# Prompt attention of a hybrid encoder: three branch stages of single heads become one stage of head pairs with rounded scores

## The chip, the cores and the metric

One core of a Trainium2 chip. The metric is the device time in microseconds of one launch, which holds both layers; lower is better. The kernel before was run three times.

## What is computed

Two layers, each on 1024 prompt tokens and 128 tokens of eight running streams. A layer projects x to 8 heads of three attention branches and to gates, attends, and merges the branches:

```python
# per branch, prompt part: q, k, v of shape (1024, 8 heads, 64), k and q of c have 96 columns
s = q k^T (+ F[t] - F[s] in branch a);  s = where(mask, s, -inf);  o = softmax(s) v
# a: causal.  b: own chunk of 64 and the two before, two key heads for eight, and a learned
#    sink per head in the maximum and in the sum.  c: causal by chunks of 64
branch_n = W_n(o_n * silu(gate_n));  m = sum_n sigmoid(g_n) * branch_n;  x = LayerNorm(alpha x + m W_o)
```

Matrices are float32. Where the kernel multiplies with TensorE's rounded type float32r, it splits both factors into a rounded part and the rest (hi, lo) and adds hi*hi + hi*lo + lo*hi.

## The kernel before

A layer is a loop body over stages: projections (L240), forget sums, latent keys, `prompt_attention` three times, for the branches a, b and c (L2085), the streams' attention (L1193), the up projection and the output projection. Each stage ends with a barrier of all engines (`Phase.end`, L123). x is kept in SBUF transposed and split, `xh` and `xl`, until the prompt attention ends.

`prompt_attention` handles one branch. Four head pairs; the first three are a hardware loop, the last is written out. A pair has 16 subblocks, numbered n: head u = n // 8, query tile a = n % 8, so the two heads come one after the other. Query tile a has a + 1 key tiles of 128 in branches a and c, and at most two in b. A subblock goes through these parts:

- **prep** (L982, L1075): load q and k of the next head row-wise, turn four tiles at a time on TensorE into a bank of `tr`, copy the bank to `qt` or `kt`. ACT copies q's two banks, DVE k's two. For a, q and k have two further columns (ones and F), made by DVE (`extra`), so the matmul adds F[t] - F[s]; for b one further row and one further key column hold the sink.
- **score** (L999): float32 matmuls into one of two pairs of banks of `ss`, in columns of up to 512; in b a one-column matmul for the sink (L1005); then a bfloat16 matmul adds the mask (L1012). DVE takes the maximum (L1133), ACT the exps with their sum (L1091).
- **turn** (L1022): transposes of the exps, groups of up to four tiles into the two banks of `tr`; ACT copies the first of two groups, DVE the last (L1128), and takes the reciprocal.
- **pv** (L1038): the turned exps are the stationary operand (128 columns), v the moving one (64 columns). DVE multiplies by the reciprocal and by silu(gate) (L1172).
- **fill** (L1048): one token tile of 256 columns of the gates' projection, 24 float32r matmuls of 256 columns into `gacc`; ACT takes the tanh (L1105); SP stores three tiles in one DMA.

The order of these parts is a list that every engine follows. Subblock n gives turn(n), score(n+2), then fill if n is in [0, 1, 2, 6, 7, 8, 9, 14, 15], then prep if n is 2 to 5 or 10 to 13, then pv(n). The two banks of `tr` are used in turn by prep and by the turns' groups; TensorE waits before a group until the bank's group two before has been taken (`tr_taken`). The gate weights of a pair are loaded by one DMA into `graw` and split by GpSimd (L968, L970) into one of two halves of `gwh` and `gwl` (`2 * KT`), one pair ahead; for the first pair ACT and DVE split.

Of the kernel before, what the change touches and what calls it, by code (L numbers as in the profile page):

```python
# [763 lines left out]
def prompt_attention(nc, C, T, S, l, kind):  # L764
# [5 lines left out]

    ph = Phase(nc, f"att_{kind}")
    W = {"a": HD, "b": HD, "c": DC}[kind]
    X = {"a": 2, "b": 1, "c": 0}[kind]
    E = W + X
    SINK = kind == "b"
    q = ph.sb("q", [P, 2, PT, E])
    k = ph.sb("k", [P, 2, PT, E])
    v = ph.sb("v", [P, 2, PT, HD])  # L780
    sg = ph.sb("sg", [P, 2, PT, HD])
    qt = ph.sb("qt", [E, 2, SEQ])
    kt = ph.sb("kt", [E, 2, SEQ + 2])
    p = ph.sb("p", [P, 2, SEQ + 2])
    pt = ph.sb("pt", [P, 2, SEQ])
    o = ph.sb("o", [P, 2, PT, HD])
    stat = ph.sb("stat", [P, 2, 4])
    sinks = ph.sb("sinks", [E, H])
    ss = ph.ps("ss", [P, 2, 1024])
    tr = ph.ps("tr", [P, 2, 512])  # L790
    oo = ph.ps("oo", [P, 512])
# [4 lines left out]
    gwl = ph.sb("gwl", [P, 2 * KT, GW], F32R)  # L796
    gout = ph.sb("gout", [P, NT, GW])
    gacc = ph.ps("gacc", [P, 512])
    gw_loaded, gw_hi, gw_lo = ph.sem("gw_loaded"), ph.sem("gw_hi"), ph.sem("gw_lo")
    g_made, g_taken, g_stored = ph.sem("g_made"), ph.sem("g_taken"), ph.ring("g_stored", 3)  # L800
    const_ready, chain = ph.sem("const_ready"), ph.sem("chain")
    sinks_loaded = ph.sem("sinks_loaded")
    qk_loaded, v_loaded, sg_loaded = (ph.ring(n, 2) for n in ("qk_loaded", "v_loaded", "sg_loaded"))
    extra_ready = ph.sem("extra_ready")
    tr_made = ph.sem("tr_made")
    tr_taken = ph.ring("tr_taken", 2)
    s_made, max_ready, exp_ready = ph.sem("s_made"), ph.sem("max_ready"), ph.sem("exp_ready")
    pv_made, o_ready = ph.sem("pv_made"), ph.sem("o_ready")
    o_stored = ph.ring("o_stored", 2)
    branch = "abc".index(kind)  # L810
    mask = C[f"mask_{kind}"]

    def tiles(a):

        return range(max(a - 1, 0), a + 1) if kind == "b" else range(a + 1)

    def groups(a):
        n = len(tiles(a))
        return [list(range(n))[g:g + 4] for g in range(0, n, 4)]

    K = 2 * PT
    fills = [0, 1, 2, 6, 7, 8, 9, 14, 15]
    preps = {2: (1, 0), 3: (1, 1), 4: (1, 2), 5: (1, 3), 10: (2, 0), 11: (2, 1), 12: (2, 2), 13: (2, 3)}
    assert len(fills) == NT
    order = []
    for n in range(K):  # L830
        order += [("turn", n), ("score", n + 2)]
        if n in fills:
            order.append(("fill", fills.index(n)))
        if n in preps:
            order.append(("prep", preps[n]))
        order.append(("pv", n))

    order_last = [(what, n) for what, n in order
                  if not (what == "prep" and n[0] == 2) and not (what == "score" and n >= K)]

    def numbering(order):

        at, n = {}, 0
        for what, m in order:
            size = len(groups(m % PT)) if what == "turn" else int(what == "prep")
            at[what, m] = list(range(n, n + size))
            n += size
        return at, n

    steps, n_groups = numbering(order)  # L850
    steps_last, _ = numbering(order_last)
    assert n_groups % 2 == 0

    def group(i, n):


        return 4 + n_groups * i + n

    def taken_wait(eng, i, n, extra):


        eng.wait_ge(tr_taken[n % 2], 2 + (n_groups // 2) * i + n // 2 + extra)

    def columns(a):
        return len(tiles(a)) * P

    if kind == "a":
        ksrc = [T["p_a_k"][l, 0], T["p_a_v"][l, 0]]
        ksrc = [x.rearrange("(t p) h d -> p t (h d)", p=P) for x in ksrc]
    elif kind == "b":  # L870
        ksrc = [S[x][0:SEQ].rearrange("(t p) c -> p t c", p=P) for x in ("kb", "vb")]
    else:
        ksrc = [S[x][0:SEQ].rearrange("(t p) c -> p t c", p=P) for x in ("kc", "vc")]
    qsrc = S["q" + kind][0:SEQ].rearrange("(t p) c -> p t c", p=P)
    gsrc = S[f"sg{branch}"][0:SEQ].rearrange("(t p) c -> p t c", p=P)
    odst = S[f"br{branch}"][0:SEQ].rearrange("(t p) c -> p t c", p=P)

    with nc.Block() as block:
        @block.sync
        def _(sp):  # L880
            def columns_of(pair, u):

                h = 2 * pair + u
                if kind != "b":
                    return h * W, h * HD
                kv = pair // 2 if isinstance(pair, int) else nc.s_assert_within(
                    pair >> 1, 0, KVB - 1, skip_runtime_bounds_check_because="pair is below H // 2")
                return kv * HD, kv * HD

            def load_qk(pair, u):  # L890
                h = 2 * pair + u
                sp.dma_start(q[:, u, :, 0:W], qsrc[:, :, ds(h * W, W)]).then_inc(qk_loaded[u], 16)
                sp.dma_start(k[:, u, :, 0:W], ksrc[0][:, :, ds(columns_of(pair, u)[0], W)]).then_inc(qk_loaded[u], 16)

            def load_v(pair, u):
                h = 2 * pair + u
                sp.dma_start(v[:, u], ksrc[1][:, :, ds(columns_of(pair, u)[1], HD)]).then_inc(v_loaded[u], 16)
                sp.dma_start(sg[:, u], gsrc[:, :, ds(h * HD, HD)]).then_inc(sg_loaded[u], 16)

            def store(pair, u):  # L900
                sp.wait_ge(o_ready, K * pair + PT * (u + 1))
                sp.dma_start(odst[:, :, ds((2 * pair + u) * HD, HD)], o[:, u]).then_inc(o_stored[u], 16)

            if SINK:
                sp.dma_start(sinks[HD:HD + 1, :], T["sinks"][ds(l, 1), :]).then_inc(sinks_loaded, 16)
            wsrc = T["w_in"].rearrange("l (k p) n -> l p k n", p=P)

            def load_gate(pair):
                col = O_GATE + D * branch + GW * pair
                sp.dma_start(graw[:], wsrc[l, :, :, ds(col, GW)]).then_inc(gw_loaded, 16)  # L910

            def store_gate(pair, part):

                ts = slice(part * NT // 3, (part + 1) * NT // 3)
                sp.wait_ge(g_taken, 1 + NT * pair + ts.stop)
                sp.dma_start(S["gates"].rearrange("(t p) c -> p t c", p=P)
                             [:, ts, ds(D * branch + GW * pair, GW)], gout[:, ts, :]).then_inc(g_stored[part], 16)
# [63 lines left out]
        def _(pe):  # L981
# [81 lines left out]
            for g in range(4):  # L1063
                prep(0, 0, g, None)
# [1054 lines left out]
```

## Time and profile before

| | us |
|---|---|
| median of 3 runs | 3792.36 (3791.45 to 3795.2) |
| the profiled execution's own time | 3789.74 |
| its span | 3788.1 |
| prompt attention, layer 0: from the end of the last matmul before it to that of branch c | 832.2 |
| TensorE's busy time in the whole span | 3390.3 |
| VectorE (DVE), ScalarE (ACT), GpSimd (POOL) busy | 1411.7, 885.1, 125.5 |

Times in the profile are counted from the span's start. PE is TensorE's matmul row, PEld its weight loads, SP the queue that issues most DMAs. A matmul's row duration includes its way through the array, which overlaps the next matmul; the distance between starts is what it costs in a dense stream. A plain float32 matmul appears as two matmuls (two passes), a float32r one as one; both are listed as f32. PEclk is the share of TensorE's full clock that was granted.

### The profile page before, as it was taken

To read this page: it belongs to the slowest core of one execution; us is meant where nothing else is said; L and a number is where in the kernel's file an instruction comes from. 1 tells how busy PE (TensorE), PEld (TensorE's weight loads), DVE (VectorE), ACT (ScalarE), POOL (GpSimd) and SP (SyncE) were. 2 spreads that over 40 slices of the span, in tenths; PEclk is the share of its full clock that TensorE was granted. 3 is DMA by queue.
4 is the path that set the end of the run, shared out by engine and by line. 5 is a ranking of instruction groups with operands and counts; after the bars stand their busy time and mean duration, and the time that the engine had idled before them with its cause. 6 is when DMAs were issued, how large, how long until landed. Compare 5 with 4: busy or idle time off the path is not lost. (4 is left out here: it accounts for less than half of the span.)

```text
span 3788.1 us, 54850 instructions
## 1 busy us (share of the span) xinstructions
PE 3390.3 (89%) x20866; PEld 2834.0 (75%) x20866; DVE 1411.7 (37%) x3261; ACT 885.1 (23%) x1982; POOL 125.5 (3%) x64
## 2 busy tenths in 40 slices
PE   0999978998998997989969999789989999978988
PEld 0888865887997885667758888568879878855877
DVE  5114233333343332354631233334333333323556
ACT  1221212332222332220221112123322233322110
POOL 0000000100100000000000000000000001000000
PEclk9999988999999998989979999889999989988999
DMA  5322225221433225753442222342233243186533
GB/s 194 106 89 94 77 89 160 62 64 39 108 76 98 59 72 142 244 220 126 144 153 92 88 91 67 120 123 64 64 74 91 60 98 87 37 231 212 218 129 107
DMA packets 485460, 423.06 MB, mean 112 GB/s; under 512 B 300452, under 2 KB 394532, under 8 KB 482916
## 3 DMA queue, kind: packets, MB, share of 16 engines
q1 hardware_dynamic: 451444, 381.06, 33.7%
q10 hardware_dynamic: 33840, 39.66, 3.2%
q8 instruction: 110, 1.80, 0.2%
q14 instruction: 66, 0.54, 0.0%
HBM read 295.36 MB, written 127.64 MB: 112 GB/s over the span
## 5 line engine op out<-in xcount | busy, mean ns | idle before, releaser
L351 PE MATMUL proj_acc<-proj_wh,keep_xh 128*128 128x512 f32 (+1 forms) x1296 | 502.1, 387 | 12.5 <-DVE proj_wl L326 12.5
L352 PE MATMUL proj_acc<-proj_wl,keep_xh 128*128 128x512 f32 (+1 forms) x1296 | 500.8, 386 | 0.0
L353 PE MATMUL proj_acc<-proj_wh,keep_xl 128*128 128x512 f32 (+1 forms) x1296 | 500.7, 386 | 0.0
L351 PEld LDWEIGHTS proj_acc<-proj_wh,keep_xh 128*128 128x128 f32 x1296 | 244.5, 189 | 58.4 <-DVE proj_wl L326 13.3
L352 PEld LDWEIGHTS proj_acc<-proj_wl,keep_xh 128*128 128x128 f32 x1296 | 244.6, 189 | 45.7
L353 PEld LDWEIGHTS proj_acc<-proj_wh,keep_xl 128*128 128x128 f32 x1296 | 244.4, 189 | 45.7
L1820 PE MATMUL up_acc<-up_wh,up_bh 128*128 128x512 f32 x432 | 173.1, 401 | 12.8 <-DVE up_wl L1864 12.8
L326 DVE TENSOR_TENSOR proj_wl<-proj_raw,proj_wh 128x512 fp32r<-128x512 f32 (+1 forms) x144 | 96.1, 676 | 210.6 <-ACT proj_wh L321 210.6
L1056 PE MATMUL att_c_gacc<-att_c_gwh,keep_xh 128*128 (+1 forms) x576 | 170.7, 296 | 2.9 <-DVE att_c_gwl L1185 2.9
L1056 PE MATMUL att_b_gacc<-att_b_gwh,keep_xh 128*128 (+1 forms) x576 | 170.7, 296 | 2.3 <-DVE att_b_gwl L1185 2.3
L1056 PE MATMUL att_a_gacc<-att_a_gwh,keep_xh 128*128 (+1 forms) x576 | 169.9, 295 | 1.9 <-DVE att_a_gwl L1185 1.9
L1821 PE MATMUL up_acc<-up_wl,up_bh 128*128 128x512 f32 x432 | 170.4, 394 | 0.0
L1822 PE MATMUL up_acc<-up_wh,up_bl 128*128 128x512 f32 x432 | 170.2, 394 | 0.0
L1057 PE MATMUL att_c_gacc<-att_c_gwl,keep_xh 128*128 (+1 forms) x576 | 164.7, 286 | 0.0
L1057 PE MATMUL att_b_gacc<-att_b_gwl,keep_xh 128*128 (+1 forms) x576 | 164.6, 286 | 0.0
L1058 PE MATMUL att_c_gacc<-att_c_gwh,keep_xl 128*128 (+1 forms) x576 | 164.6, 286 | 0.0
L1058 PE MATMUL att_b_gacc<-att_b_gwh,keep_xl 128*128 (+1 forms) x576 | 164.5, 286 | 0.0
L1057 PE MATMUL att_a_gacc<-att_a_gwl,keep_xh 128*128 (+1 forms) x576 | 163.9, 285 | 0.0
L1058 PE MATMUL att_a_gacc<-att_a_gwh,keep_xl 128*128 (+1 forms) x576 | 163.6, 284 | 0.0
L1091 ACT ACTIVATE att_a_p<-att_a_ss,att_a_stat 128x128 f32<-128x128 f32 (+7 forms) x128 | 95.1, 743 | 255.5 <-DVE att_a_stat L1133 255.4
L1091 ACT ACTIVATE att_c_p<-att_c_ss,att_c_stat 128x128 f32<-128x128 f32 (+7 forms) x128 | 95.1, 743 | 252.9 <-DVE att_c_stat L1133 252.9
L1009 PE MATMUL att_a_ss<-att_a_kt,att_a_qt 66*128 66x512 f32 (+3 forms) x384 | 148.3, 495 | 1.7 <-DVE att_a_kt L1128 1.7
(338 smaller groups left out, 6803.6 us busy)
## 6 DMA issues: line engine op xcount, KB each, us to landing
up_gates<-scratch_gates SPq DMA_DIRECT2D x18, 1536.0 KB, 8.3
proj_raw<-in_w_in SPq DMA_DIRECT2D x48, 512.0 KB, 3.8
str_ka<-in_cache_a_kT SPq DMA_DIRECT2D x16, 1024.0 KB, 9.0
str_va<-in_cache_a_v SPq DMA_DIRECT2D x16, 1024.0 KB, 5.3
scratch_sg<-proj_out SPq DMA_DIRECT2D x54, 256.0 KB, 2.1
up_br<-scratch_br SPq DMA_DIRECT2D x54, 256.0 KB, 8.2
scratch_gates<-att_a_gout SPq DMA_DIRECT2D x24, 384.0 KB, 2.6
scratch_gates<-att_b_gout SPq DMA_DIRECT2D x24, 384.0 KB, 2.7
```

The lines of the kernel that those rows point to most:

```text
L326: nc.vector.tensor_tensor(wl[:, u, kt, 0:w], raw[:, kt // 2, kt % 2, 0:w], wh[:, u, kt, 0:w].bitcast(F32), ALU.subtract).then_inc(w_ready[ ...
L351: nc.tensor.matmul(bank, hi, wh[:, u, kt, 0:w], start=kt == 0, stop=False)
L352: nc.tensor.matmul(bank, hi, wl[:, u, kt, 0:w], start=False, stop=False)
L353: mm = nc.tensor.matmul(bank, lo, wh[:, u, kt, 0:w], start=False, stop=kt == KT - 1)
L1009: nc.tensor.matmul(ss[:, s, c:c + cw], lhs, kt[:, u, first + c:first + c + cw], start=True, stop=not last)
L1056: nc.tensor.matmul(gacc[:, 0:GW], hi, wh, start=kt_ == 0, stop=False)
L1057: nc.tensor.matmul(gacc[:, 0:GW], hi, wl, start=False, stop=False)
L1058: mm = nc.tensor.matmul(gacc[:, 0:GW], lo, wh, start=False, stop=kt_ == KT - 1)
L1091: nc.scalar.activation(p[:, s, 0:w], ss[:, s, 0:w], ACT.Exp, bias=stat[:, s, 0:1], accum_out=stat[:, s, 1:2]).then_inc(exp_ready, 1)
L1820: nc.tensor.matmul(acc[:, a, :], bh[:, u, k, :], wh[:, k, cols], start=k == 4 * n, stop=False)
L1821: nc.tensor.matmul(acc[:, a, :], bh[:, u, k, :], wl[:, k, cols], start=False, stop=False)
L1822: mm = nc.tensor.matmul(acc[:, a, :], bl[:, u, k, :], wh[:, k, cols], start=False, stop=k == 4 * n + 3)
```

## The change

One call of `prompt_attention` per layer handles all three branches. Its 12 units (branch, pair) are written out in full; there is no hardware loop and no barrier between branches. A unit again has 16 subblocks, now numbered m: query tile a = m // 2, head u = m % 2, so the two heads go in step.

- Scores: the turned q and k are kept as hi and lo in float32r. For each bank of a prep ACT writes hi and then DVE writes lo, and only then is the bank free. A score is three float32r matmuls. The rows are 65, 64 and 96 for a, b and c (`ROWS`). In a only -F[s] is added. In b the sink is copied by DVE into a column of `ss` before the maximum; the keys are prepared once per pair.
- Values: v is the stationary operand, 64 columns, and the turned exps the moving one, 128 columns. Head 0 writes partitions 0 to 63 of `oo` and head 1 partitions 64 to 127 (`tile_position`). The result is transposed: DVE copies it to `ot`, TensorE turns it back once per pair and query tile (`back`), DVE multiplies each half.
- Fills: the same 108 per layer, now at m in [2, 3, 4, 5, 6, 8, 10, 12, 13]. GpSimd splits all gate weights in two halves into one buffer; `graw` holds half of the weights, `gout` three token tiles, and each tile is stored by its own DMA.
- q and k are loaded one at a time into two row buffers (`row`); v and silu(gate) per pair, two units ahead.

The diff cut to its core:

```diff
+UNITS = [(kind, pair) for kind in "abc" for pair in range(H // 2)]
+SUBS = 2 * PT
+ROWS = {"a": HD + 1, "b": HD, "c": DC}
+def preparations(n):
+    kind = UNITS[n][0]
+    return [(x, u, half) for u in range(2) for x in "qk" for half in range(2) if not (kind == "b" and x == "k" and u)]
+def attention_order():
+    order = [("prep", 0, *what) for what in preparations(0)] + [("score", 0, 0), ("score", 0, 1)]
+    fills = [2, 3, 4, 5, 6, 8, 10, 12, 13]
+    for n in range(len(UNITS)):
+        ahead = preparations(n + 1) if n + 1 < len(UNITS) else []
+        for m in range(SUBS):
+            order.append(("turn", n, m))
+            if m + 2 < SUBS:
+                order.append(("score", n, m + 2))
+            elif n + 1 < len(UNITS):
+                order.append(("score", n + 1, m + 2 - SUBS))
+            if m % 2 == 0 and m:
+                order.append(("back", n, m // 2 - 1))
+            elif m == 0 and n:
+                order.append(("back", n - 1, PT - 1))
+            if m in fills:
+                order.append(("fill", n, fills.index(m)))
+            if ahead and m >= 3 and m != 5:
+                order.append(("prep", n + 1, *ahead.pop(0)))
+            if m % 2:
+                order.append(("value", n, m // 2))
...
-    graw = ph.sb("graw", [P, KT, GW])
-    gwh = ph.sb("gwh", [P, 2 * KT, GW], F32R)
-    gout = ph.sb("gout", [P, NT, GW])
+    graw, gout = ph.sb("graw", [P, KT // 2, GW]), ph.sb("gout", [P, 3, GW])
+    gwh, gwl = ph.sb("gwh", [P, KT, GW], F32R), ph.sb("gwl", [P, KT, GW], F32R)
...
+            def load_gate(n, half):
+                if 2 * n + half:
+                    sp.wait_ge(gw_lo, 2 * n + half)
...
+                    if t == 0 and n + 1 < len(UNITS):
+                        load_gate(n + 1, 0)
+                    if t == NT - 1 and n + 1 < len(UNITS):
+                        load_gate(n + 1, 1)
...
+            for n in range(len(UNITS)):
+                for half in range(2):
+                    k = slice(4 * half, 4 * half + 4)
+                    pool.wait_ge(gw_loaded, 16 * (2 * n + half + 1))
+                    if n:
+                        pool.wait_ge(g_made, NT * n)
+                    nc.gpsimd.tensor_copy(gwh[:, k], graw[:]).then_inc(gw_hi, 1)
...
+                    nc.tensor.matmul(bank, hi, khi, start=True, stop=False)
+                    nc.tensor.matmul(bank, hi, klo, start=False, stop=False)
+                    nc.tensor.matmul(bank, lo, khi, start=False, stop=c + cw < w)
...
+                        half = slice(u * HD, u * HD + HD)
+                        mm = nc.tensor.matmul(oo[half, 0:P], v[:, n % 2, t, slice(0, HD) if kind == "b" else half],
+                                              pt[:, u, j * P:(j + 1) * P], start=j == 0, stop=j == len(tiles) - 1,
+                                              skip_group_check=True, tile_position=(0, u * HD))
...
+            def back(n, a):
+                g = groups["back", n, a][0]
+                pe.wait_ge(ot_ready, PT * n + a + 1)
+                bank_free(pe, g)
+                nc.tensor.transpose(tr[:, g % 2, 0:P], ot[:, a % 2, :], C["ident"][:]).then_inc(tr_made, 1)
...
+                act.wait_ge(tr_made, g + 1)
+                nc.scalar.activation(prepared((qh, kh), n, x, u, half), tr[0:ROWS[UNITS[n][0]], g % 2, :], ACT.Copy)\
+                    .then_inc(hi_made, 1)
...
+                dve.wait_ge(hi_made, preps[n, x, u, half] + 1)
+                nc.vector.tensor_tensor(prepared((ql_, kl_), n, x, u, half), tr[0:ROWS[UNITS[n][0]], g % 2, :],
+                                        prepared((qh, kh), n, x, u, half).bitcast(F32), ALU.subtract)\
+                    .then_inc(tr_taken[g % 2], 1)
...
-                for kind in "abc":
-                    prompt_attention(nc, C, T, S, l, kind)
+                prompt_attention(nc, C, T, S, l)
```

## Rows read from the trace of the kernel before

**Rows 1.** The page, busy time of each engine.
```profile
PE 3390.3 (89%) x20866; PEld 2834.0 (75%) x20866; DVE 1411.7 (37%) x3261; ACT 885.1 (23%) x1982; POOL 125.5 (3%) x64
```

**Rows 2.** Windows: stretch, length, busy PE, PEld, DVE, ACT, POOL, PEclk, DMA share, GB/s.
```profile
633.20:1465.40 832.20, 778.85 (x5896) 692.54 (x5896) 311.64 (x850) 248.90 (x609) 58.25 (x23) 0.97 0.29 73
...
936.00:957.00 21.00, 9.41 (x51) 7.52 (x50) 5.52 (x11) 4.37 (x8) 0.18 (x3) 0.69 0.75 183
```

**Rows 3.** Timeline of PE at the ends of a and b: start, us, operation, idle before.
```profile
934.78 0.28 PE L1056 MATMUL att_a_gacc<-att_a_gwh,keep_xh 128*128 128x256 f32 x1
934.90 0.28 PE L1057 MATMUL att_a_gacc<-att_a_gwl,keep_xh 128*128 128x256 f32 x1
...
935.85 1.89 PE L1045 MATMUL att_a_oo<-att_a_v,att_a_pt 128*128 128x64 f32 x16
947.29 1.94 PE L995 MATMUL att_b_tr<-keep_ident,att_b_q 128*65 128x128 f32 x8 [9.55 <-DMA att_b_k<-scratch_kb]
...
1171.86 1.94 PE L995 MATMUL att_c_tr<-keep_ident,att_c_q 128*96 128x128 f32 x8 [11.21 <-DMA att_c_k<-scratch_kc]
```

**Rows 4.** Timeline of PE in the projections.
```profile
299.68 0.39 PE L351 MATMUL proj_acc<-proj_wh,keep_xh 128*128 128x512 f32 x1
299.90 0.39 PE L352 MATMUL proj_acc<-proj_wl,keep_xh 128*128 128x512 f32 x1
```

**Rows 5.** Timeline of PE, then of ACT, in branch a at a turn of five tiles.
```profile
671.41 0.61 PE L1027 MATMUL att_a_tr<-keep_ident,att_a_p 128*128 128x128 f32 x4
672.85 0.33 PE L1027 MATMUL att_a_tr<-keep_ident,att_a_p 128*128 128x128 f32 x1 [0.84 <-ACT att_a_qt L1085]
673.02 1.02 PE L1009 MATMUL att_a_ss<-att_a_kt,att_a_qt 66*128 66x512 f32 x2
...
671.33 0.90 ACT L1091 ACTIVATE att_a_p<-att_a_ss,att_a_stat 128x768 f32<-128x768 f32 x1 [2.81 <-DVE att_a_stat L1133]
...
672.22 0.58 ACT L1085 ACTIVATE att_a_qt<-att_a_tr 66x512 f32<-66x512 f32 x1
```

**Rows 6.** Timeline of PE in the streams' attention, where the array is tiled.
```profile
1492.64 0.39 PE L1374 MATMUL str_ssa<-str_own_tri,str_lfo 128*128 128x128 f32 x2
1492.95 0.72 PE L1384 MATMUL str_ssc<-str_qtc,str_wkt 64*128 64x128 f32 x8
...
1529.33 0.27 PE L1440 MATMUL str_tr<-keep_ident,str_pc 128*16 128x128 f32 x1
1529.53 0.34 PE L1487 MATMUL str_oo<-str_vb,str_ptb 128*64 128x64 f32 x4
...
1530.06 0.49 PE L1418 MATMUL str_ssb<-str_kb,str_qxb 128*128 128x128 f32 x2
1530.38 0.29 PE L1419 MATMUL str_ssb<-str_ktob,str_qxb 128*128 128x16 f32 x2
...
1538.30 1.08 PE L1473 MATMUL str_oo<-str_va,str_pta 128*32 128x128 f32 x32
1539.31 0.42 PE L1477 MATMUL str_oo<-str_voa,str_poa 16*32 16x128 f32 x8
```

**Rows 7.** Groups by line and form: busy us, mean ns | idle before.
```profile
L441 DVE TENSOR_TENSOR keep_xl<-proj_acc,keep_xh 128x512 fp32r<-128x512 f32 x36 | 23.4, 687 | 93.1 <-ACT keep_xh L387 92.8
L1085 ACT ACTIVATE att_a_pt<-att_a_tr 128x512 f32<-128x512 f32 x64 | 37.8, 590 | 25.0 <-PE att_a_tr L1027 25.0
L1133 DVE TENSOR_REDUCE att_c_stat<-att_c_ss 128x1 f32<-128x640 f32 x16 | 13.2, 825 | 8.5 <-PE att_c_ss L1012 8.5
L1133 DVE TENSOR_REDUCE att_b_stat<-att_b_ss 128x1 f32<-128x257 f32 x112 | 47.7, 425 | 28.0 <-PE att_b_ss L1012 25.0
L970 POOL TENSOR_TENSOR att_b_gwl<-att_b_graw,att_b_gwh 128x2048 f32 x4 | 18.2, 4546 | 0.7 <-POOL att_b_gwh L968 0.7
L968 POOL CAST att_b_gwh<-att_b_graw 128x2048 f32 x4 | 7.6, 1890 | 196.6 <-DMA att_b_graw<-in_w_in 196.6
```

**Rows 8.** DMA issues: KB each, median us to landing.
```profile
proj_raw<-in_w_in SPq DMA_DIRECT2D x48, 512.0 KB, 3.8
```

More of the change, by code:

```diff
@@ L808, in prompt_attention @@
[L808 to L873, printed above, removed]
@@ L874, in prompt_attention @@
-    qsrc = S["q" + kind][0:SEQ].rearrange("(t p) c -> p t c", p=P)
-    gsrc = S[f"sg{branch}"][0:SEQ].rearrange("(t p) c -> p t c", p=P)
-    odst = S[f"br{branch}"][0:SEQ].rearrange("(t p) c -> p t c", p=P)
+    groups, preps = {}, {}
+    for what, n, *of in order:
+        if what == "prep":
+            preps[n, *of] = len(preps)
+            groups[what, n, *of] = [len(groups_all(groups))]
+        elif what == "turn":
+            first = len(groups_all(groups))
+            groups[what, n, *of] = [first + i for i in range(len(copied_groups(UNITS[n][0], of[0] // 2)))]
+        elif what == "back":
+            groups[what, n, *of] = [len(groups_all(groups))]
@@ new lines, in prep_of, with keys, bank_free, copied @@
+    def prep_of(n, x, u, half):
+        return groups["prep", n, x, 0 if UNITS[n][0] == "b" and x == "k" else u, half][0]
+    def keys(tile, n, u):
+        return tile[0:ROWS[UNITS[n][0]], n % 2, 0 if UNITS[n][0] == "b" else u]
+    def bank_free(eng, g):
+        if g >= 2:
+            eng.wait_ge(tr_taken[g % 2], g // 2)
+    def copied(eng, g):
+        eng.wait_ge(tr_taken[g % 2], g // 2 + 1)
+    def sub(n, m):
+        return SUBS * n + m
+    loads = [(n, x, u) for n in range(len(UNITS)) for x, u, half in preparations(n) if half == 0]
@@ L895, in load_v @@
[L895 to L905, printed above, removed]
@@ L1082, in _, with prepared @@
+            for what, *of in order:
+                {"prep": prep, "score": score, "turn": turn, "value": value, "back": back, "fill": fill}[what](*of)
+        def prepared(tiles, n, x, u, half):
+            return tiles["qk".index(x)][0:ROWS[UNITS[n][0]], n % 2, u, 512 * half:512 * half + 512]
         @block.scalar
         def _(act):
-            def copy(dst, src):
-                return nc.scalar.activation(dst, src, ACT.Copy)
-            def exps(i, n):
-                s, a = n % 2, n % PT
-                w = columns(a) + SINK
-                act.wait_ge(max_ready, K * i + n + 1)
-                nc.scalar.activation(p[:, s, 0:w], ss[:, s, 0:w], ACT.Exp, bias=stat[:, s, 0:1],
-                                     accum_out=stat[:, s, 1:2]).then_inc(exp_ready, 1)
@@ L1190, in prompt_attention, with groups_all @@
+            dve.wait_ge(sink_loaded, 16)
+            for what, *of in order:
+                if what == "prep":
+                    prep(*of)
+                elif what == "score":
+                    highest(*of)
+                elif what == "turn":
+                    turn(*of)
+                elif what == "value":
+                    value(*of)
+                elif what == "back":
+                    back(*of)
     ph.end()
+def groups_all(groups):
+    return [g for gs in groups.values() for g in gs]
```

499 lines of the change are left out of this document (232 added, 267 removed).

## The prediction

> **What bounds the kernel now.** I read the page's busy times first: TensorE has work in 89% of the span, no other engine in more than 37% [rows 1]. Then the windows by stage: layer 0's prompt attention, from the last matmul of the stage before to the last of branch c, takes 832 us with TensorE busy for 779 and the clock near full [rows 2]. TensorE is the bound, and what it costs is the distance from one matmul's start to the next, not the duration in a row, which holds a tail that overlaps the next. So I took distances from the timeline: a rounded (float32r) matmul of 512 columns 0.227 us and of 256 columns 0.12 [rows 3, 4]; a transpose 0.11; a plain float32 matmul is two passes, 0.43 each at 512 columns and 0.22 at 256 by the same slope [rows 5]; a value matmul of 64 columns 0.112 per pass, because each pass loads 128 columns of weights (16 passes in 1.89 less the tail) [rows 3]. Counts times distances give 757 us: fills 2592 x 0.12 = 311, values 1392 x 0.112 = 156, scores with masks 172, turns 696 x 0.109 = 76, preparations 384 x 0.109 = 42. The rest is the start, two boundaries between branches, and waits.
>
> **The change on TensorE's own time**, per layer. Values: 1392 passes of 0.112 (156 us) become 348 pair key tiles. Four 32-column tiles ran side by side there: 32 passes in 1.01 us, so 0.22 per key tile whatever the number of heads beside each other [rows 6]; 348 x 0.219 = 76 us. But such a block is entered and left: a transpose to the first 64-column tile takes 0.20 instead of 0.11, so 0.09 of standing, the same on the way out, and the first weight load is no longer hidden (L1418 to L1419 0.32 instead of 0.22, so 0.10, and half that for 64 columns) [rows 6]. 0.34 for each of 96 blocks is 33 us. Gain 47. Scores of a and c: a head's two passes were 7.8 us, three terms are 18 x 0.227 (512 columns), 6 x 0.174 (384, interpolated), 6 x 0.12 and 6 x 0.112 = 6.5 us; 16 heads gain 21. A float32r matmul of 128 columns has no row: its floor is a weight load, 0.112, its ceiling a float32 pass at twice the streaming, 0.21, 12 us per layer more in all; I take the floor, since 256 columns already run at 0.12, and keep the ceiling for the range. Scores of b: two passes of 256 and the sink's matmul, 4.6 us per head, become 2.9; but ROWS is now 64, and a 64-row matmul is where the stream stage stands 0.09 before it (L1374 to L1384) [rows 6]; with the exposed load and the way back to the 128-row mask 0.32 for each of 64 blocks, 20.5 us. Loss 7. The 96 back transposes cost 10.5, the key rows of b that are turned once save 3.5. Sum: -54 us per layer, 704 left. The fills' 2592 matmuls are unchanged.
>
> The Trainium skill (TensorEngine Tiling (Array Packing), Key Properties) says that changing the tiling mode drains TensorE, changing the tile alone doesn't. Its rule is what makes 64 rows dear where 65 cost nothing; without it the same sum would stand 54 us per layer lower. The same skill (TensorE: Matmul & The Clock Gate, Back-to-back issue gap) gives some 131 ns for a matmul of 512 columns in a sustained stream. By that the score terms would be cheaper by 16 x 18 x 0.096 = 28 us per layer, an estimate; the trace has 0.227 in the densest stage, and the trace decides.
>
> **Boundaries.** Two of three phases go: the idle of 9.55 us before b and 11.2 before c [rows 3], and about 5 us each that the half clock (1.2 of 2.4 GHz) around them costs (granted 0.69 over 21 us [rows 2], of which some 10 us with matmuls). -31.
>
> **New waits at the score and turn banks.** This is where I spent most of the working. Before, a prepared bank (L995) was freed by one copy. Now ACT rounds it (0.59, as L1085) and then DVE subtracts (0.69, as L441) [rows 7], so it is held 1.7 us with the latencies (about 0.3 from TensorE's last start to the reader, 0.15 back), and both engines take work strictly in order. The trace shows the price already: at 671.4 the second group of a turn waits 1.1 us because ACT had exps of 0.90 us to do before the prepared bank's copy [rows 5]; about once per head of a and c, 7 us per branch, and some 4 more in b: 18 that go. By hand for the new order, from the end F of the fill of step 6 in a: TensorE prepares until F+0.44; ACT does tanh until 0.6, then rounds until 1.25; DVE subtracts until 1.98, only then copies turn 7 (2.71) and takes the maximum of five tiles (0.825, until 3.78); exps until 4.7; only then does ACT round the bank of step 7 (5.3) and DVE subtract (6.07). Turn 8's second group wants that bank; TensorE had reached it at 4.5. Steps 7 and 8 take 10.4 us against 8.2 of work, 2.2 of waiting; steps 9-10 and 11-12, with wider maxima and exps, 2.65 each. With 0.2 around step 4: 7.7 us per unit of a and c. In b (maximum 0.43 [rows 7] after a sink copy) 2.2 per pair of steps with preparations at 6 to 9, and 0.6 elsewhere: 5.0. The unit before b has fewer preparations and the last unit none: 28 + 22 + 23 = +73 us per layer. What would hide it is a fill in steps 7, 9 and 11, and there is none.
>
> **New wait at the head change.** The gate weights have one buffer now. After the last fill (step 13) GpSimd must cast and subtract one half (0.95 + 2.28, halves of its rows [rows 7]), then SP loads the second half (3.8 for 512 KB [rows 8], up to 4.2 with small rows beside it), then cast and subtract again: 11.4 us with latencies until fill 0 at step 2 can start. TensorE's work in between is 6.8 us from b to b, 5.4 from b to c, 9.1 within a or c. So b waits 4.6 three times and 6.0 once. In a and c its own queue chain (DVE copy, back's multiplications, copy before value) comes to 12.2, 3.1 above the work, and covers GpSimd; a to b 2.5. Together 3 x 3.1 x 2 + 2.5 + 3 x 4.6 + 6.0 = +41. SP's own queue: 108 gate stores instead of 36 lie in the fills' shadow; row loads are issued three steps or more ahead of their use (over 6 us).
>
> **Start, end.** Only two row buffers: the third and fourth load come behind the wait for the first weight split, and the first fill starts about 8 us later, of which some 6 remain. The last back and store: +1.5. Half clock after the waits of b: between nothing and 3.4 us each; I take 3. A drain at an idle engine costs nothing: -4. DVE and ACT stay below 60%.
>
> **Sum** per layer: -54 -31 -18 +73 +41 +6 +1.5 +3 -4 = +17.5; two layers +35. The profiled execution took 3789.7 (span 3788.1), so 3825; the median of the runs is 2.6 above it, so **3828 us**.
>
> **Rivals.** *The split is hidden* (faster): if ACT and DVE catch up so that split waits are no larger than before's 18 us, the sum loses 55 per layer: 3718. For it: both engines are idle most of the time; against: the 1.1 us wait under a lighter queue [rows 5]. It decides at one place, the second group of turns 8, 10 and 12. Chance 0.20; the sum crosses no change when the 73 is below 55. *Mode changes cost little* (faster): all 160 per layer free, 3721, 0.08; only b's 64 rows free (as 65 rows are), 3787, no change, 0.09. *The clock falls at each head change* (slower): TensorE waits at 22 of them; before's boundary had about 10 us at half, 5 lost: 22 x 5 less the 6 counted gives 3932. The waits are 3 to 6 us, the boundary's were 9.5 and more; 0.10. The Trainium skill (TensorE: Matmul & The Clock Gate, Why this matters for your kernels) warns against idle gaps between bursts of matmuls. *The halves don't run side by side*: 76 us more per layer, 3980; four tiles did, 0.03. The forecast, with its own spread of 3790 to 3880, has 0.50.
>
> **Numbers.** 0.2% is about what a measurement of this kernel can tell from no change, 3785 to 3800. Faster by more: the two faster rivals, 0.28, and a slice of the forecast: 0.32. Same: 0.09 and a slice: 0.11. Slower 0.57. The range 3715 to 3895 takes in the faster rivals and, above, the ceiling of 128-column terms (+24) and clock losses (+27); the falling clock and the serial halves stay outside.
>
> **What would show it.** One stage from about 644 on without a 9.5 us hole; L1045's successor in 348 x 4 passes per layer at 0.055 each; 0.2 us between starts at every value block and b score; TensorE waiting in turn for DVE's subtraction, 1.2 to 1.8 us, three to five times a unit; TensorE waiting at the fill for GpSimd, longest in b; more time in b than its work. It is wrong if the banks' waits sum to under 40 us per layer, if 64-row scores start 0.11 after a transpose, or if the clock stays at half after head changes.

## The result, and the profile after

The changed kernel takes 3809.3 us (median; 3801.8 to 3823.7), the kernel before 3791.6 in the same session; the ratio is 1.0051, 95% interval 1.0038 to 1.0065. It is slower, by 19 us where 35 were forecast. The profiled execution took 3808.6 us (span 3807.0). Each ratio in this document is to the kernel before in the same session; one execution of e3_start took 6178 us at a granted clock of 0.81 and is in no ratio.

The page of the changed kernel, busy times, against [rows 1]:

```profile
PE 3316.3 (87%) x21250; PEld 2745.7 (72%) x21250; DVE 1480.3 (39%) x3623; ACT 922.5 (24%) x2056; POOL 172.0 (5%) x116
```

Windows of layer 0, against [rows 2]: the whole attention, its a, b and c (from, to, length, then busy time of PE, PEld, DVE, ACT, POOL, granted clock, DMA share, GB/s):

```profile
632.00:1468.90 836.90, 739.53 (x6088) 644.86 (x6088) 345.62 (x1030) 267.56 (x646) 81.50 (x49) 0.96 0.26 71
669.00:945.00 276.00, 252.97 (x2165) 224.02 (x2164) 116.73 (x306) 97.48 (x217) 22.76 (x14) 0.99 0.23 63
945.00:1192.00 247.00, 220.82 (x1689) 185.41 (x1687) 104.58 (x401) 66.88 (x202) 28.86 (x18) 0.96 0.29 81
1192.00:1468.90 276.90, 252.46 (x2179) 224.20 (x2179) 114.09 (x296) 94.53 (x210) 23.02 (x14) 0.99 0.22 60
```

TensorE has 39 us less to do in the stage (778.9 before), and the stage is 4.7 us longer (7.2 in layer 1). What TensorE waits for there (total us, times, longest):

```profile
PE att_tr L1020 <- DVE att_kl L1124: 21.1, 19, 1.2
PE att_gacc L1055 <- POOL att_gwl L971: 15.6, 4, 5.6
PE att_tr L987 <- DMA att_row<-scratch_qa: 15.2, 2, 9.5
PE att_tr L1020 <- DVE att_ql L1124: 14.3, 14, 1.1
PE att_oo L1037 <- DVE att_pt L1142: 10.1, 22, 1.0
PE att_tr L987 <- DVE att_row L1116: 7.7, 2, 6.2
PE att_tr L1046 <- DVE att_ot L1151: 6.0, 10, 0.6
```

The two lines on L1124 are the split bank: 35.4 us in 33 waits, three a unit. Before each of them one matmul's row also runs to its end uncovered: the last start to the idle time is 0.27 us where the next start would come after 0.11, so a wait costs some 0.16 us more than its idle time, and the 33 cost some 41 us. The forecast's place for it is in the timeline of steps 7 and 8 of a unit of a:

```profile
694.68 0.65 PE L987 MATMUL att_tr<-keep_ident,att_row 128*65 128x128 f32 x4
695.22 0.80 DVE L1135 TENSOR_REDUCE att_stat<-att_ss 128x1 f32<-128x640 f32 x1
...
696.11 0.80 ACT L1082 ACTIVATE att_p<-att_ss,att_stat 128x640 f32<-128x640 f32 x1 [2.20 <-DVE att_stat L1135]
...
696.90 0.58 ACT L1072 ACTIVATE att_kh<-att_tr 65x512 fp32r<-65x512 f32 x1
...
697.51 0.69 DVE L1124 TENSOR_TENSOR att_kl<-att_tr,att_kh 65x512 fp32r<-65x512 f32 x1 [1.49 <-ACT att_kh L1072]
...
698.25 0.33 PE L1020 MATMUL att_tr<-keep_ident,att_p 128*128 128x128 f32 x1 [1.24 <-DVE att_kl L1124]
```

The key bank is full by 695.3; ACT rounds it at 696.9, behind exps that wait for DVE's maximum; DVE subtracts at 697.5; the bank's next user starts at 698.25. Nothing here is short of engine time: DVE is busy 41% of the stage. The order is what costs. The Trainium skill (TensorE: Matmul & The Clock Gate, Architectural detail) calls ACT and DVE strict first-in-first-out; the trace agrees: ACT was idle from 695.3 to 696.11 with a full bank to round.

At the head change out of b, PE and then GpSimd:

```profile
1188.89 0.28 PE L1046 MATMUL att_tr<-keep_ident,att_ot 128*128 128x128 f32 x1
1194.74 0.58 PE L1055 MATMUL att_gacc<-att_gwh,keep_xh 128*128 128x256 f32 x1 [5.58 <-POOL att_gwl L971]
1195.12 0.42 PE L1056 MATMUL att_gacc<-att_gwl,keep_xh 128*128 128x256 f32 x1
1195.34 0.41 PE L1057 MATMUL att_gacc<-att_gwh,keep_xl 128*128 128x256 f32 x1
```

```profile
1182.75 1.04 POOL L969 CAST att_gwh<-att_graw 128x1024 fp32r<-128x1024 f32 x1 [51.76 <-PE att_gacc L1057]
1183.87 2.36 POOL L971 TENSOR_TENSOR att_gwl<-att_graw,att_gwh 128x1024 fp32r<-128x1024 f32 x1
1191.23 1.04 POOL L969 CAST att_gwh<-att_graw 128x1024 fp32r<-128x1024 f32 x1 [5.00 <-DMA att_graw<-in_w_in]
1192.35 2.34 POOL L971 TENSOR_TENSOR att_gwl<-att_graw,att_gwh 128x1024 fp32r<-128x1024 f32 x1
```

From 1182.75 to 1194.7 is the chain of cast, subtract, load, cast, subtract: 11.9 us (11.4 forecast). After it fill matmuls start 0.21 to 0.22 apart instead of 0.12: the granted clock is half (1.2 of 2.4 GHz) for 3.4 to 6.8 us at each of b's four waits in layer 0, starting between 3.2 us before the wait's end and that end.

### The profile page after: what moved, and what is told of

It reads as the page before. It is cut to its first block and busy times, and to the rows that moved or that the text cites. A ratio compares the mean times of both kernels' runs of the same rounds, so it can differ in the third digit from the quotient of the medians.

```text
span 3807.0 us, 53778 instructions
## 1 busy us (share of the span) xinstructions
PE 3316.3 (87%) x21250; PEld 2745.7 (72%) x21250; DVE 1480.3 (39%) x3623; ACT 922.5 (24%) x2056; POOL 172.0 (5%) x116
## 5 line engine op out<-in xcount | busy, mean ns | idle before, releaser
L1055 PE MATMUL att_gacc<-att_gwh,keep_xh 128*128 128x256 f32 x1728 | 514.9, 298 | 32.0 <-POOL att_gwl L971 31.9
L1057 PE MATMUL att_gacc<-att_gwh,keep_xl 128*128 128x256 f32 x1728 | 495.9, 287 | 0.0
L1056 PE MATMUL att_gacc<-att_gwl,keep_xh 128*128 128x256 f32 x1728 | 495.7, 287 | 0.0
L1082 ACT ACTIVATE att_p<-att_ss,att_stat 128x257 f32<-128x257 f32 (+9 forms) x384 | 249.4, 650 | 724.2 <-DVE att_stat L1135 724.1
L1055 PEld LDWEIGHTS att_gacc<-att_gwh,keep_xh 128*128 128x128 f32 x1728 | 338.6, 196 | 35.4 <-POOL att_gwl L971 34.4
L1056 PEld LDWEIGHTS att_gacc<-att_gwl,keep_xh 128*128 128x128 f32 x1728 | 336.0, 194 | 0.0
L1057 PEld LDWEIGHTS att_gacc<-att_gwh,keep_xl 128*128 128x128 f32 x1728 | 335.1, 194 | 0.0
L1020 PE MATMUL att_tr<-keep_ident,att_p 128*128 128x128 f32 x1392 | 245.1, 286 | 74.7 <-DVE att_kl L1124 42.1
L1135 DVE TENSOR_REDUCE att_stat<-att_ss 128x1 f32<-128x257 f32 (+9 forms) x384 | 244.6, 637 | 95.4 <-PE att_ss L1011 86.3
L1008 PE MATMUL att_ss<-att_kh,att_qh 64*128 64x256 f32 (+9 forms) x512 | 200.3, 391 | 1.7 <-DVE att_kl L1124 1.7
L1813 PE MATMUL up_acc<-up_wh,up_bh 128*128 128x512 f32 x432 | 172.6, 400 | 12.8 <-DVE up_wl L1857 12.8
```

Of the source, the lines that this page charges most:

```text
L1008: nc.tensor.matmul(bank, hi, khi, start=True, stop=False)
L1020: mm = nc.tensor.transpose(tr[:, g % 2, (j % 4) * P:(j % 4 + 1) * P], p[:, m % 2, j * P:(j + 1) * P], C["ident"][:])
L1055: nc.tensor.matmul(gacc[:, 0:GW], hi, gwh[:, k, :], start=k == 0, stop=False)
L1056: nc.tensor.matmul(gacc[:, 0:GW], hi, gwl[:, k, :], start=False, stop=False)
L1057: mm = nc.tensor.matmul(gacc[:, 0:GW], lo, gwh[:, k, :], start=False, stop=k == KT - 1)
L1082: nc.scalar.activation(p[:, s, 0:w], ss[:, s, 0:w], ACT.Exp, bias=stat[:, m % 4, 0:1], accum_out=stat[:, m % 4, 1:2]).then_inc(exp_ready, 1)
```

## The experiments

"Attention" is the stage in both layers together, from the last matmul ahead of it to its own last one, in the profiled runs: 1664.7 us before, 1676.6 changed. The profiled span grew by 18.9. Of this 11.9 are in the attention and 12.4 in the decode streams behind it (146.8 to 151.8 us in layer 0, 144.6 to 152.0 in layer 1); the other stages are 5.4 shorter together. The streams' stage shows another pattern of half clock in each run below, though none touches it, and takes 144 to 159 us. Whether the change has a part in its 12 us stays open, so causes are read from the attention column. It is one trace a kernel, but the two layers of a trace agree within 3 us, except in e6_values (863 and 854).

| kernel | ratio to before, 95% | attention | against changed |
|---|---|---|---|
| changed | 1.0051 (1.0038 to 1.0065) | 1676.6 | |
| e1_fills | 0.9993 (0.9983 to 1.0003) | 1661.6 | -15.0 |
| e2_rows65 | 1.0012 (0.9999 to 1.0024) | 1660.5 | -16.1 |
| e3_start | 1.0002 (0.9987 to 1.0016) | 1666.7 | -9.9 |
| e4_keepgate | 0.9900 (0.9883 to 0.9916) | 1625.8 | -50.8 |
| e5_scores | 0.9933 (0.9915 to 0.9951) | 1633.0 | -43.6 |
| e6_values | 1.0123 (1.0106 to 1.0140) | 1716.8 | +40.2 |
| e9_behind | 0.9977 (0.9962 to 0.9993) | 1658.0 | -18.6 |
| e12_wholegate | 0.9786 (0.9761 to 0.9812) | 1579.7 | -96.9 |
| e8_parts | 0.9653 (0.9636 to 0.9669) | 1531.1 | -145.5 |
| e10_plain | 0.9783 (0.9759 to 0.9807) | 1573.0 | -103.6 |
| e7_all | 0.9605 (0.9589 to 0.9621) | 1502.5 | -174.1 |
| e11_around | 0.9492 (0.9469 to 0.9515) | 1469.7 | -206.9 |

**e1_fills, whole fills at other steps.**

```diff
-    fills = [2, 3, 4, 5, 6, 8, 10, 12, 13]
+    fills = [2, 4, 6, 7, 8, 9, 10, 11, 13]
```

> The nine fills stand at steps 2, 4, 6 to 11 and 13 of each unit, so that the steps 7, 9 and 11, which prepare a bank and had no fill, have one; steps 3, 5 and 12 lose theirs. First and last fill stay where they were. Theory (the second group of a turn waits for the bank that ACT rounds and DVE subtracts, and a fill hides it): TensorE's idle time before the turns, ended by DVE's subtraction, falls from 35 us per layer to under 12, some 5 us come back at steps 5 and 12, and the kernel takes 3765 to 3785 us, against 3809 for the changed kernel. Rival (the two engines' queues are late as a whole, and a fill only moves the wait): the sum of waits before turns stays at 35 us or more per layer and the time is 3800 to 3815.

Waits of layer 0:

```profile
PE att_tr L1020 <- DVE att_o L1163: 9.2, 8, 1.1
PE att_oo L1037 <- DVE att_ql L1124: 9.0, 11, 0.8
PE att_tr L1020 <- DVE att_ql L1124: 6.8, 7, 1.0
PE att_tr L1020 <- DVE att_kl L1124: 5.8, 6, 1.0
```

Neither holds as written, and both in part: 3793 us lies between their ranges. The split's waits before turns fell from 35.4 to 12.6, but 18.2 came back at other waits for the same queue (turns behind DVE's multiplication L1163, values), and the clock fell to half for 3.4 us four times in a and at its end in layer 0, three of them 2 us behind a new wait of 1.15 us before step 13's turn, where step 12 has no fill now. 7.5 us per layer are left.

**e2_rows65, branch b with 65 rows.**

```diff
-ROWS = {"a": HD + 1, "b": HD, "c": DC}
+ROWS = {"a": HD + 1, "b": HD + 1, "c": DC}
...
+    nc.vector.tensor_scalar(row[:, load_of[n, "k", u] % 2, :, HD:HD + 1], C["fsum"][:, :, 0:1], 0.0, None, ALU.mult)
```

> Branch b's scores have 65 rows again: the key row's last column is written as zero by DVE, so the scores don't change. Theory (a matmul of 64 rows changes the mode of the array, 65 rows don't): starts from a turn to a score of b fall from 0.20 us to 0.03-0.12, the score's to the mask's from 0.21 to 0.12; 0.32 us for each of 64 scores is 20 us per layer. Some 6 us of it come back, because GpSimd's chain at the head change of b then has less work of TensorE beside it (5 scores per change less 0.3 each, 4 changes): 3780. Rival 1 (all of it comes out): 3768. Rival 2 (TensorE stands there for something else, such as the exps): 3805 to 3812.

The same score in the changed kernel and here, timeline of PE:

```profile
1051.31 0.38 PE L1020 MATMUL att_tr<-keep_ident,att_p 128*128 128x128 f32 x2
1051.62 0.38 PE L1008 MATMUL att_ss<-att_kh,att_qh 64*128 64x256 f32 x1
1051.84 0.28 PE L1009 MATMUL att_ss<-att_kl,att_qh 64*128 64x256 f32 x1
1051.96 0.27 PE L1010 MATMUL att_ss<-att_kh,att_ql 64*128 64x256 f32 x1
1052.16 0.28 PE L1011 MATMUL att_ss<-keep_mask_b,keep_ident 128*128 128x256 bf16 x1
```

```profile
1051.31 0.38 PE L1022 MATMUL att_tr<-keep_ident,att_p 128*128 128x128 f32 x2
1051.44 0.36 PE L1010 MATMUL att_ss<-att_kh,att_qh 65*128 65x256 f32 x1
1051.64 0.28 PE L1011 MATMUL att_ss<-att_kl,att_qh 65*128 65x256 f32 x1
1051.76 0.28 PE L1012 MATMUL att_ss<-att_kh,att_ql 65*128 65x256 f32 x1
1051.88 0.28 PE L1013 MATMUL att_ss<-keep_mask_b,keep_ident 128*128 128x256 bf16 x1
```

One row more is 0.28 us less: the turn's last start to the score 0.04 instead of 0.21, the first term 0.20 instead of 0.22, the last term to the mask 0.12 instead of 0.21 (means of b). 64 of them are 18 us per layer; the forecast had 0.32 and 20.5. TensorE's busy time falls by 15.5 (739.5 to 724.0), the stage by 8: the rest is waiting again, for the back's copy (6.0 to 9.1), the prepared banks (4.0 to 6.5) and GpSimd (15.6 to 17.2). The theory's mechanism held and rival 2 fell, but more than the 6 us expected came back: 3799 us, where 3780 was written.

**e3_start, the loads' order.**

```diff
+            sp.dma_start(sink[:], ...)            # behind load_row(1)
             load_gate(0, 0)
             load_vs(0)
-            load_gate(0, 1)                       # now behind load_row(3),
-            load_vs(1)                            # with load_vs(1)
```

> The sinks' load is issued behind the first two rows, and the second half of the first gate weights, which waits for GpSimd, behind the fourth row. Theory (at the stage's start DVE waits for the sinks, queued behind gates and values, before it can write the decay column, idle 6.2 us, and the third row's load is queued behind the wait for the gate's split, idle 5.7 us; the clock stays at half for that time): the two idles fall under 3 us together, the clock is full some 10 us earlier, 9 to 14 us less per layer, 3782 to 3792. Rival (the wait only moves to the first fill, whose weights now come later): the idle before the first fill grows by 7 us or more, 3800 to 3812.

The idle times of 6.2, 5.7 and 1.5 us became 1.5, 4.0 and 2.4, half clock ended 7 us earlier after the stage's start, and the stage is 5 us shorter per layer: short of the 9 expected, because a row's load still takes 4 us that nothing covers and 2 us more are waited for GpSimd in layer 0 (15.6 to 17.6). The ratio's fall is larger (0.5%) than the stage explains; what the other half is stays open.

**e4_keepgate, one pair's gate weights for all.** The loads and splits for units 1 to 11 are left out, so their gates are computed from the first pair's weights.

```diff
-            for n in range(len(UNITS)):
+            for n in range(1):
...
-                    pe.wait_ge(gw_lo, 2 * (n + 1))
+                    pe.wait_ge(gw_lo, 2)
```

> The gate weights of the first pair are kept for all 12 units: their other loads and splits are left out (so the gates of the other units are computed with the wrong weights), every matmul stays. Theory (GpSimd's chain of split, load, split is what fill 0 waits for, and the clock falls because of it): the 16 us per layer before the fill at the head changes of b go, and the stretches of 3 to 7 us at half clock behind them too, up to 12 us per layer: 3755 to 3780. Rival 1 (the clock falls without these waits too): 3777 to 3785 with half clock still there. Rival 2 (row loads, DVE's queue or the stores take GpSimd's place): 3795 to 3812.

As the theory had it (3757 us): no wait at fill 0, no half clock from 706 to the stage's end in layer 0, 25 us per layer, 15.6 of it waiting and most of the rest clock.

**e5_scores, scores undone.**

```diff
-                    nc.tensor.matmul(bank, hi, khi, start=True, stop=False)
-                    nc.tensor.matmul(bank, hi, klo, start=False, stop=False)
-                    nc.tensor.matmul(bank, lo, khi, start=False, stop=c + cw < w)
+                    nc.tensor.matmul(bank, hi, khi, start=True, stop=c + cw < w)
```

> The scores alone are undone: rows are turned and copied once, by ACT, as plain float32, and one plain product takes the place of the three rounded terms; DVE's subtraction goes. All numbers against the changed kernel. Theory (the forecast's own terms: three terms save 21 us per layer in a and c and some 25 in b before the mode changes, which stay here; the split banks' waits of 35 us fall to the 14 or so of a single copy): 21 us more and no less than 5 fewer at the banks, net +15 to +25 per layer, so 30 to 50 us slower than the changed kernel, 0.8 to 1.3%. Rival (the three terms bring nothing once their split is paid: TensorE waited for the split as long as it saved): within 10 us of the changed kernel or faster, with the waits before turns gone.

```profile
631.90:1448.60 816.70, 756.04 (x5833) 611.51 (x5832) 298.23 (x942) 267.12 (x646) 81.34 (x49) 0.96 0.27 73
```

The theory fell and the rival held, though not all waits before turns went. TensorE has 16.5 us more to do (756.0) and the stage is 20 shorter; turns wait 12.8 us in all instead of 37. In this order the three terms cost 22 us per layer.

**e6_values, values undone.**

```diff
-                        mm = nc.tensor.matmul(oo[half, 0:P], v[...], pt[:, u, j * P:(j + 1) * P], ..., tile_position=(0, u * HD))
+                        mm = nc.tensor.matmul(oo[:, half], pt[:, u, j * P:(j + 1) * P], v[...], ...)
```

> The values alone are undone: weights stationary (128 columns of probabilities), 64 columns of values streamed, one matmul per head and key tile, no column halves, and no turning back (DVE multiplies the copied accumulator). Against the changed kernel. Theory (1392 passes of 0.112 are 156 us per layer; 76 in halves, 33 of entering and leaving and 10.5 for the turns back take their place): +36 per layer less some 6 of waiting for the accumulator's copy, 60 to 73 us slower, 1.6 to 1.9%. Rival 1 (the head change of b has more of TensorE's work beside it, so that GpSimd's 16 us of waits and the half clock after them shrink too): 30 to 55 us slower. Rival 2 (the halves don't save what they should, since the drains were hidden in waits): over 73 us slower is excluded by it, under 20 us speaks for it.

20 us per layer by the stage, 27 us in all by the ratios: below the theory's range by either, in rival 1's by the stage alone, above rival 2's bound. It isn't a clean undoing. GpSimd's wait is gone, as rival 1 had it, but values now wait up to 2.3 us at the head changes of b, and half clock grows from 61 to 112 us in layer 0 where rival 1 had it shrink. The trace tells these apart. Take the distances between TensorE's starts, without idle time, without the uncovered row ends before waits, and with what ran at half clock counted half: TensorE's work at full clock. It is 708 us per layer in the changed kernel and 745 here. The halves save 37 us per layer of work, as the theory had it (36); in layer 0 31 fewer us of waiting and 25 more lost to half clock hide part of it.

**e8_parts, fills in halves behind the prepared bank.**

```diff
+    steps = [2, 3, 4, 5] + [m for m in range(6, 12) for _ in range(2)] + [12, 13]
...
-            if m in fills:
-                order.append(("fill", n, fills.index(m)))
             if ahead and m >= 3 and m != 5:
                 order.append(("prep", n + 1, *ahead.pop(0)))
+            order += [("fill", n, *what) for what, at in zip(parts, steps) if at == m]
...
-                    pe.wait_ge(gw_lo, 2 * (n + 1))
+                    pe.wait_ge(gw_lo, 2 * n + part + 1)
...
-                        pool.wait_ge(g_made, NT * n)
+                        pool.wait_ge((g_first, g_made)[half], NT * n)
```

> The fills alone are moved, in halves: each fill's 24 matmuls are issued as two parts (k tiles 0 to 3 and 4 to 7), the 18 parts stand behind the prepared bank instead of ahead of it, one part at steps 2 to 5, 12 and 13, two at steps 6 to 11. Part 0 of fill 0 waits only for the first half of the gate weights, and GpSimd splits that half as soon as part 0 of the last fill is done. Theory (both kinds of wait are a question of what stands beside ACT's and DVE's split and GpSimd's chain): waits before turns under 8 us per layer (35), waits for GpSimd under 5 (16), no half clock in b: 25 to 45 us less per layer than the changed kernel, 3720 to 3765 us. Rival (as the moved whole fills showed, a wait comes back at the next thing DVE's queue holds, the back's multiplications and the probabilities' copies, since DVE and ACT work strictly in order): the sum of all waits for DVE stays above 40 us, 3780 to 3800.

Layer 0's waits at the probabilities and the prepared bank, and its window:

```profile
PE att_oo L1039 <- DVE att_pt L1146: 10.2, 22, 1.0
PE att_tr L989 <- issue: 8.7, 6, 1.6
...
PE att_tr L1022 <- DVE att_pt L1146: 1.6, 7, 0.2
```

```profile
632.80:1398.10 765.30, 718.67 (x6089) 638.57 (x6088) 355.84 (x1030) 264.08 (x646) 81.88 (x49) 0.97 0.28 77
```

Same matmuls, same instructions on DVE and ACT, 73 us per layer less, more than the theory expected: no wait for the split's subtraction before a turn and none for GpSimd is left, and in layer 0 the clock is full from 690 on. The rival fell: all waits for DVE come to 22 us, 8.5 of them at the start of the stage, where it had over 40.

**e9_behind and e12_wholegate, which part of it.** e9 has whole fills at the old steps but behind the prepared bank; e12 has the halves with the old waits for both halves of the weights.

> Whole fills at the changed kernel's own steps (2 to 6, 8, 10, 12, 13), but in each step the prepared bank comes ahead of the fill instead of behind it. It tells which part of the kernel with fills in halves did the work. Theory (a fill hides the split only where it stands between the prepared bank and the next turn; steps 7, 9 and 11 have no fill and keep their waits): waits before turns fall from 35 to 15 to 25 us per layer, GpSimd's 16 us stay, 20 to 45 us less than the changed kernel in all. Rival 1 (the order within a step decides, whatever the step): waits before turns under 8 us, 50 to 70 us less. Rival 2 (it was the fill at every step that did it): waits before turns stay at 30 or more, within 15 us.

> The kernel with fills in halves, without the early gate weights: part 0 of fill 0 waits for both halves of the weights, GpSimd and the load of the second half wait for the last fill's end, as in the changed kernel. Theory (the gate chain is a wait of its own, 16 us and more per layer since TensorE reaches fill 0 sooner now, and the clock falls behind it): 15 to 25 us per layer come back against the kernel with fills in halves, all of it at fill 0, with half clock after each of b's: 3695 to 3715 us. Rival (the gate chain is hidden anyway once the fills are spread): 3660 to 3670.

```profile
PE att_gacc L1055 <- POOL att_gwl L971: 15.7, 4, 5.4
...
PE att_tr L1020 <- DVE att_kl L1124: 13.9, 13, 1.1
...
PE att_tr L987 <- issue: 8.7, 6, 1.6
...
PE att_tr L1020 <- DVE att_ql L1124: 7.5, 7, 1.1
```

That is e9: 21.4 us at turns, as its theory expected for the steps without a fill, but 8.7 are new, the prepared bank's own wait, and the kernel is 28 us faster than the changed one by the ratios. e12's wait for GpSimd and its window:

```profile
PE att_gacc L1057 <- POOL att_gwl L973: 15.3, 4, 5.0
```

```profile
633.20:1423.20 790.00, 729.09 (x6089) 646.69 (x6088) 355.99 (x1030) 264.46 (x646) 81.58 (x49) 0.96 0.27 75
```

In e12 GpSimd's wait is there again and half clock at each of the four, as its theory had it (3711 us). So e12 against changed prices the split banks at 48 us per layer (96.9 / 2), the 5.6 us less at the backs and the prepared bank's 4.7 more taken in. And e8 against e12 prices the gate chain at 24: 15 waiting, the rest clock; e4 said 25. Whole fills moved alone (e1, e9) bring 7 to 9.

**e10_plain, e8 with plain scores.**

> The kernel with fills in halves, with the scores undone (one plain float32 product, one copy by ACT). Theory (the three terms are worth some 16 us per layer of TensorE's work, which their waits of 37 us outweighed in the changed kernel; with the fills behind the prepared banks there is nothing left to outweigh it): 20 to 35 us slower than the kernel with fills in halves, 3682 to 3700 us. Rival (ACT's and DVE's extra work per bank still costs somewhere): same or faster, 3640 to 3665.

```profile
632.60:1417.60 785.00, 740.16 (x5832) 605.75 (x5832) 298.44 (x943) 264.90 (x646) 81.66 (x49) 0.98 0.28 75
```

Against e8 TensorE is busy 21.5 us more and the stage 21 longer: with the split hidden the three terms gain in full what TensorE saves, 42 us for both layers where 20 to 35 were expected (49 by the ratios). The same edit has the other sign in e5.

**e7_all and e11_around, everything together.** e7 is e8 with e2 and e3; e11 puts one of two parts ahead of the prepared bank.

```diff
+            if len(here) == 2:
+                order.append(here.pop(0))
             if ahead and m >= 3 and m != 5:
                 order.append(("prep", n + 1, *ahead.pop(0)))
+            order += here
```

> The fills in halves of the kernel beside this one, together with 65 rows in b and the loads' order at the start. Theory (65 rows brought only 6 of their 18 us per layer because TensorE then waited for GpSimd and DVE; with those waits covered by fills the 18 come out whole, and the start brings its 5): 35 to 50 us less than with the fills in halves alone, 3680 to 3725 us, below both kernels. Rival (in b DVE's and ACT's chain per step is the bound, not TensorE, so what TensorE saves there is waiting again): 12 to 25 us less than with the fills alone.

> The kernel with everything mended (fills in halves, 65 rows, the start's order), with one part of a fill ahead of the prepared bank and one behind it at steps 6 to 11. Theory (there the prepared bank itself waits 1.1 to 1.6 us once or twice per unit, some 10 us per layer, behind DVE's copy of the bank before; a part ahead hides that, and 1.4 us behind is enough for most of the split): 5 to 15 us faster than the kernel with everything mended, 3628 to 3638 us. Rival (1.4 us behind isn't enough for the split of 3.3 us: ACT rounds only after the exps): waits before turns return, 0.5 to 1 us at three turns a unit, 20 to 50 us slower.

```profile
PE 3237.4 (90%) x21250; PEld 2722.8 (76%) x21250; DVE 1500.4 (42%) x3631; ACT 922.7 (26%) x2056; POOL 172.8 (5%) x116
```

```profile
633.60:1368.50 734.90, 702.97 (x6088) 637.27 (x6088) 355.72 (x1034) 267.76 (x646) 81.92 (x49) 0.98 0.30 81
```

```profile
PE att_oo L1045 <- DVE att_pt L1156: 11.3, 22, 1.0
...
PE att_tr L995 <- issue: 0.5, 3, 0.2
```

e7 is below e8 by 14 us per layer in the stage (18 us in all by the ratios), nearer to its rival than to its theory. e11 gains 16 more per layer, where 5 to 15 for both were expected: the prepared bank's wait is gone and the split's did not return, so 1.4 us behind it is enough. The clock stays full with it: in e7 it fell to half for 3.4 us twice, each time at a prepared bank's wait of 1.58 us. At 3600.0 us it is 5.1% faster than the kernel before (ratio 0.9492), the fastest of all.

## Why the prediction was right, point by point

The sign and the range held, partly by luck, because errors cancelled. The work of TensorE was right within 4 us; what was wrong is the size of two waits, too large, and a third and some small ones, too small. Per layer, in us:

- **TensorE's own work**, -54 forecast. Busy time fell by 39, but half clock and row ends that a wait leaves uncovered are in it. At full clock and without them, counted as for e6, the work is 758.6 before and 708 changed: -51 (e8 has 704, -55), against 757 and 704 forecast. Its parts: Values, -47 forecast: 1391 passes took 145.7, the new ones with the way out of each block take 90.9, and the way in some 9 more (0.21 instead of 0.11 for each of 96), -45. A block's way in and out cost 0.25, not 0.34, and the old passes 0.105, not 0.112; these two cancelled. Scores of a and c, -21 forecast: up to the mask they fell from 126.0 to 116.7, so three terms cost 7.3 per head and not 6.5, and the start behind a turn fell from 0.12 to 0.04 for 128 of them, 10 more: -19. Scores of b: +7 forecast, -5 measured (53.2 to 48.1 with what stands before them); the old ones stood 0.18 behind the turn, which wasn't counted. The floor for 128 columns (0.112) held.
- **Split banks**, +73 forecast, 48 measured by e12; the idle time alone is 35.4, under the 40 that the text named as its refutation, and some 41 with the row ends. The mechanism and its three turns per unit are as written; the step that failed is its size. The schedule by hand had 2.2 to 2.65 us for two steps where the trace idles 1.0 to 1.24. From the fill's end (692.68) DVE's second subtraction ends after 5.5 us where 6.07 were written: the copy, the maximum and the exps end 0.16, 0.44 and 0.5 ahead. In the trace an engine's next row starts up to 0.1 before the last one's end, which a sum of row lengths doesn't have. The old banks' waits, -18 forecast, were 17.8.
- **Gate chain and clock**, +41 and +3 forecast, 24 to 25 measured with the clock (e4, e8 against e12): the largest miss. b's three waits were 3.3 instead of 4.6, the last 5.6 (6.0 forecast); the step that failed is the 3.1 at each change within a and c, which never came: in layer 0 TensorE doesn't wait at the first fill there, and nowhere at these changes for over 1 us. The clock was undersized: of 24 us at half at b's waits in layer 0 some 19 had matmuls in them, so 9 were lost.
- **Boundaries**, -31 forecast: 20.8 idle, and 19 us of work at half clock there, 9 lost: -30.
- **Start**, +6 and +1.5 forecast. TensorE stands 22.9 us (9.5, 6.2, 5.7, 1.5) against 11.3 before, and half clock lasts 37.5 against 20.5: +15. The forecast missed DVE's wait for the sinks, queued behind the gate and value loads (6.2 us); e3 shows it.
- **Not in the forecast at all**: 10.1 us of values waiting for the probabilities' copy, and 10 at the back and the prepared banks.
- **The sum closes.** Layer 0, changed less before: work at full clock -50, half clock +3, uncovered row ends at 94 waits instead of 31 +8, the start's idle time +12, the boundaries' -21, the waits for gate weights +12 (15.6 instead of 3.4), all other waits +41 (58.8 instead of 17.8): +4.7 in all, as measured. The forecast's -4 for drains at an idle engine can't be told apart in it.
- **Rivals.** "The split is hidden" was false for this order and true for another (e8): its place, the second group of turns 8, 10 and 12, was right. "64 rows free" fell by the 0.28 us per score. "The clock falls at each head change" happened at b's and at none of the others. In layer 1 it also fell once in a's first unit, behind the split's wait of 1.25 us at step 8.

## What to carry to other kernels

An engine that is 40% busy can still hold the bound: ask in what order its queue serves a shared bank, and put independent work right behind the instruction that fills the bank, at every step that fills one (here 1.4 us were enough). Price waits together: a saving on the bound engine showed partly as waiting until the covers were in place, and moving whole fills alone (e1, e9) brought a tenth of what the halves brought (15 and 19 of 146 us). A stationary buffer that must be re-split can be freed and waited for by halves.

## What was not expected of the hardware

The same three-term product was worth -22 us per layer in one order of fills and +21 in the other. The clock fell to half not only at waits of 3.3 us and more: in e1 it fell behind one of 1.15 us, in e6 around one of 1.75, both in stretches with no fill, and in e7 at the prepared bank's waits of 1.58 with parts of fills at every step around them. In e11, where no wait of over 1.0 us is left after the start, it stayed full from 668 to the stage's end at 1369. Why it fell behind some waits of 1.1 to 1.6 us and not behind most of them stays open. A product of 64 rows costs 0.28 us more than one of 65: the Trainium skill (TensorEngine Tiling (Array Packing), Key Properties) has the drain for a change of mode, and the trace agrees for rows that no tile position was asked for.
